# Inner products over two 64x64 blocks at once, and a compact masked product, in a triangular inverse

## The edit

The inner products take two 64x64 blocks of `M` (128 columns) as one stationary side, and move only the changed columns of the two blocks of `XT` (2 x 32). The PSUM bank then holds, for each of the two row halves `k`, the products with both blocks' columns, of which those of block `k` are used. The masked product reads only those, in four instructions of 64 partitions x 256 elements instead of two of 128 x 512, and stores them side by side (`T1half`); the outer products read them from there as contiguous columns.

```diff
-        XTpairs, T1pairs = (area(at, 4 * NT, 2, CH) for at in (A_GQ + 2048, A_TR + 2048))
+        XTpairs = area(A_GQ + 2048, 4 * NT, 2, CH)
+        T1half = area(A_TR + 2048, 4 * NT, 2, CH // 2)
+
+        def halves(x, v, second):
+
+            return x.rearrange("p k (s h z) -> p k s h z", h=2, z=2 ** (v + 1))[:, :, :, second, :]
...
-                def inner_products(dr):
+                def inner_products(dr, v):
 
                     for n in range(8):
                         g, u = 2 * dr + n // NT, n % NT
-                        for c, k in ((0, 0), (1, 1), (0, 1), (1, 0)):
-                            mm = pe.matmul(bank[2 * dr + c][rows[k], CH * n:CH * (n + 1)], M[rows[c], g, 2 * u + k, :],
-                                           XT[rows[c], g, 2 * u + k, :], start=True, stop=True)
+                        for c in range(2):
+                            mm = pe.matmul(bank[2 * dr + c][:, CH * n:CH * (n + 1)],
+                                           M[rows[c], g, 2 * u:2 * u + 2, :].rearrange("p k n -> p (k n)"),
+                                           halves(XTpairs[rows[c], 8 * dr + n, :, :], v, 1 - dr), start=True, stop=True)
                     mm.then_inc(s.lv_mm1.up, 1)
...
                         for c, k in ((0, 0), (1, 1), (0, 1), (1, 0)):
-                            right = T1pairs[rows[k], 8 * dr + n, c:c + 1, :]
                             mm = pe.matmul(bank[2 * dr + k][rows[c], at], X[rows[k], g, 2 * u + c, :],
-                                           changing(right, v, 1 - dr)[:, 0], start=True, stop=True)
+                                           T1half[rows[k], 8 * dr + n, c, :], start=True, stop=True)
...
                     v.wait_ge(*s.lv_mm1(2 * q + dr + 1))
+                    z = 2 ** (q + 1)
                     for c in range(2):
-                        v.tensor_tensor(T1pairs[:, 8 * dr:8 * dr + 8, c, :],
-                                        bank[2 * dr + c][:, :].rearrange("p (x n) -> p x n", n=CH),
-                                        gmask(dr, 3 + q), ALU.mult).then_inc(s.lv_T1.up, 1)
+                        for k in range(2):
+                            kept = gmask(dr, 3 + q)[rows[k]].rearrange("p x (s h z) -> p x s h z", h=2, z=z)[:, :, :, 1 - dr, :]
+                            ins = v.tensor_tensor(
+                                T1half[rows[k], 8 * dr:8 * dr + 8, c, :].rearrange("p x (s z) -> p x s z", z=z),
+                                bank[2 * dr + c][rows[k], :].rearrange("p (x k s z) -> p x k s z", x=8, k=2, z=z)[:, :, k],
+                                kept, ALU.mult)
+                        ins.then_inc(s.lv_T1.up, 1)
```

More of the change, by code:

```diff
@@ L1224, in level_in @@
                         first_level(dr)
-                    inner_products(dr)
+                    inner_products(dr, v)
                     inverse_transposes(2 * dr, v)
```

## The computation

```python
kb = kc * bc[..., None]
m = jnp.where(strict, jnp.einsum("nbhid,nbhjd->nbhij", kb, kc) * decay, 0.0)
eye = jnp.eye(C, dtype=m.dtype)                      # C = 64
t_inv = jnp.linalg.solve(eye + m, jnp.broadcast_to(eye, m.shape))
u = t_inv @ (vc * bc[..., None])
w = t_inv @ (kb * jnp.exp(G)[..., None])
```

## Baseline

| what | value |
|---|---|
| time, median of 3 runs | 2139.97 us (2137.65 to 2142.11) |
| profiled execution: span | 2140.2 us |
| TensorE matmul busy | 2075.1 us (97%), 14758 records |
| VectorE busy | 1568.6 us (73%) |
| ScalarE busy | 1150.2 us (54%) |
| inverse, layer 0 (244.76 to 296.00): matmul / VectorE busy | 43.76 / 31.36 us of 51.24, granted clock 0.97 |
| inverse, layer 1 (1139.30 to 1186.10): matmul / VectorE busy | 39.04 / 26.78 us of 46.80, granted clock 0.97 |
| DMA share in both stretches | 0.01 and 0.02 |

### Its profile

The page is one execution under the profiler, slowest core; times in us unless marked ns, Lnnn a source line. Parts: engine busy times, 40 slices in busy tenths (PEclk is TensorE's granted clock), DMA queues, the critical chain, the costliest instruction groups (busy, mean ns, idle before and its releaser), DMA issues. The chain is left out here.

```text
span 2140.2 us, 36023 instructions
## 1 busy us (share of the span) xinstructions
PE 2075.1 (97%) x14758; PEld 1719.5 (80%) x14758; DVE 1568.6 (73%) x2201; ACT 1150.2 (54%) x1581; POOL 143.6 (7%) x118
## 2 busy tenths in 40 slices
PE   8999899999999999998998999999999999999997
PEld 5887687888888888877876899788888888888886
DVE  4546665889567555447466667699999999999998
ACT  4253433332432222234544345588888888888886
POOL 0013520000000000000045100100000000000000
PEclk9999999999999999998999999999999999999999
DMA  6700034454254544412000544599999999999995
GB/s 265 269 21 2 3 121 158 177 202 170 81 222 181 210 180 193 181 62 105 34 1 4 218 177 158 205 395 383 376 378 374 394 375 382 384 381 383 376 410 196
DMA packets 68486, 470.13 MB, mean 220 GB/s; under 512 B 7712, under 2 KB 8672, under 8 KB 14048
## 3 DMA queue, kind: packets, MB, share of 16 engines
q1 hardware_dynamic: 62464, 441.62, 53.4%
q10 hardware_dynamic: 4704, 21.98, 2.7%
q0 software_dynamic: 1152, 4.19, 0.5%
HBM read 455.15 MB, written 12.62 MB: 219 GB/s over the span
## 5 line engine op out<-in xcount | busy, mean ns | idle before, releaser
L2464 DVE TENSOR_TENSOR wsp_l<-ring,wsp_h 128x1024 fp32r<-128x1024 f32 x528 | 643.3, 1223 | 47.0 <-ACT wsp_h L1574 11.9
L1574 ACT CAST wsp_h<-ring 128x1024 fp32r<-128x1024 f32 x528 | 555.3, 1054 | 135.2 <-PE bank L718 79.3
L716 PE MATMUL bank<-wsp_h,xTs_h 128*128 128x512 f32 x704 | 282.5, 401 | 1.2 <-issue 0.8
L718 PE MATMUL bank<-wsp_h,xTs_l 128*128 128x512 f32 x704 | 275.4, 391 | 0.0
L717 PE MATMUL bank<-wsp_l,xTs_h 128*128 128x512 f32 x704 | 274.0, 389 | 0.0
L2094 ACT CAST dsp_h<-ring 128x1024 fp32r<-128x1024 f32 x66 | 69.2, 1048 | 244.3 <-PE bank L1449 172.7
L3071 DVE TENSOR_TENSOR dsp_l<-ring,dsp_h 128x1024 fp32r<-128x1024 f32 x66 | 80.9, 1225 | 145.5 <-ACT dsp_h L2094 145.2
L1342 PE MATMUL bank<-u_hi,gsp_h 128*128 128x512 f32 (+1 forms) x512 | 174.1, 340 | 0.0
L1342 PE MATMUL bank<-u_hi,gsp_l 128*128 128x512 f32 (+1 forms) x512 | 172.0, 336 | 0.0
L1342 PE MATMUL bank<-x_lo,gsp_h 128*128 128x512 f32 (+1 forms) x512 | 172.0, 336 | 0.0
L2370 DVE SCALAR_TENSOR_TENSOR products<-ring,cond_rows 128x1024 bf16<-128x1024 f32 x128 | 156.4, 1222 | 5.0 <-DVE dsp_l L3071 0.5
(11 more groups left out here) (399 smaller groups left out, 4109.6 us busy)
## 6 DMA issues: line engine op xcount, KB each, us to landing
ring<-in_moe_tiles_dram SPq DMA_DIRECT2D x264, 1024.0 KB, 6.9
ring<-in_ada_tiles_dram SPq DMA_DIRECT2D x48, 1024.0 KB, 4.8
ring<-in_ffn_tiles_dram SPq DMA_DIRECT2D x33, 1024.0 KB, 6.8
ring<-in_gate_tiles_dram SPq DMA_DIRECT2D x32, 1024.0 KB, 6.8
ring<-in_in_tiles_dram SPq DMA_DIRECT2D x22, 1024.0 KB, 4.8
arena<-in_branch_tiles_dram ACTq DMA_DIRECT2D x8, 1024.0 KB, 7.5
ring<-in_out_tiles_dram SPq DMA_DIRECT2D x8, 1024.0 KB, 4.8
x_rows<-arena SPq DMA_DIRECT2D x1, 3584.0 KB, 16.0
```

Source lines behind the costliest of these rows:

```text
L716: pe.matmul(o, xTs[0][:, kk, :], whi[:, k, :], start=(kk == 0), stop=False)
L718: mm = pe.matmul(o, xTs[1][:, kk, :], whi[:, k, :], start=False, stop=(kk == KD - 1))
L1574: act.copy(wsp[0][:, g % 4, :], half_slot(MOE0, g)).then_inc(s.gq_o.up, 1)
L2464: v.tensor_tensor(wsp[1][:, g % 4, :], half_slot(MOE0, g), wsp[0][:, g % 4, :], ALU.subtract).then_inc(s.gq_pt.up, 1)
```

## Expected

The prediction took TensorE, waiting for instructions, to bound the inverse; ten levels at about 0.9 us saved each, 9 us in all, gave 2131 us, with 2123 to 2139 us in 8 of 10 cases.

## Timing with the edit

New time over old: 1.0031, so close to no change.

The changed kernel took 2143.33 us (median of 12 runs) against 2140.01 us of the kernel before (12 runs); the ratio is 1.0031, with a 95% interval of 1.0018 to 1.0045. It is slower, by 0.3%. The ratio is larger than that of the medians (1.0016), because 2 of the 12 runs of the changed kernel took 2159 and 2162 us, at a mean granted clock of 0.987; the last experiment comes back to them.

What follows compares the result with a forecast made beforehand.

Steps and rivals of the forecast that it cites:

- TensorE sets the pace of a level: Inverse of the delta branch, five levels per layer: TensorE takes 7.84 us for a level of layer 1, VectorE waits.
- Part of a level is spent waiting for instructions, and fewer of them end that: Inverse levels: 272 pairs arrive at 29 ns each; 208 would take 6.0 us, saving about 0.9 us a level, 9 in all.
- A set's time goes by the number of its instructions, about 18 ns a pair: Inner products of the inverse: 64 matmul records take 1.13 to 1.16 us, the same for 64 moving columns as for 32.
- A wide set takes about 1.05 us: Inner products of the inverse: 32 records with 128-column stationary sides and 64 moving columns should take about 1.05 us.
- Moving fewer columns gives nothing: Inner products of the inverse: a set of 64 records takes as long with 32 moving columns as with 64.
- Four masked instructions take 1.4 to 1.7 us instead of 1.29, and are covered: VectorE's masked products in the inverse: longer, but covered by transposes and the other direction's outer products (2.1 us).
- The strongest way to slower: Inverse: wide sides don't overlap between row halves, a set takes 1.7 us, costing 11 us, 2151 us; slower at all: 0.08.

Runs made afterwards that it cites:

- the last experiment: The changed kernel with 128 instead of 64 moving columns in each inner product: 2144.97 us (5 runs), ratio 1.0036 to the kernel before.

## Looking back

### Why the prediction was right or wrong

The forecast was 2131 us, faster by 0.4%; the kernel became slower by 0.3%. The main cause is the width of the stationary side: a set of 32 matmul records with 128-column sides takes 2.00 us, where 64 records with 64-column sides took 1.16. With 20 sets that is 17 us more on the engine that sets the pace, and the change gives back less than that. With the narrow inner products put back alone, the compact masked product kept, the kernel took 2139.88 us beside 2139.27 of the kernel before (ratio 1.0004, 0.9995 to 1.0014).

Point by point:

- **TensorE sets the pace of a level.** Right. In the changed kernel its rows follow one another almost without a gap through the middle levels.
- **Part of a level is spent waiting for instructions, and fewer of them end that.** Right, in mechanism and in size. With half of the narrow products left out, so that a set has 32 records as in the change, the waits put down to "issue" fell from 9.0 to 1.8 us in the two inverses, three middle levels of layer 1 together shrank from 24.12 to 20.88 us (23.87 in the kernel before, 24.84 in the changed one), and the kernel took 2131.20 us, 8.7 less than with all of them and 8.1 less than the kernel before. The forecast had 9. The Trainium skill, page "Runtime: NRT & Kernel Launch", section "Instruction fetch mechanics", says that instructions come in blocks of 256 and that fetching them is mostly hidden. Here it isn't: the kernel before waited 5.5 us on "issue" in the inverse of layer 1, and between its waits at 1157.20 and 1161.30 us lie 127 pairs of weight load and matmul (15, 8 and 104), 254 instructions, which fits such blocks. So does the count of packets in the instruction queue, 119 before and 114 after: 5 fewer for 1280 instructions fewer.
- **A set's time goes by the number of its instructions, about 18 ns a pair.** Wrong. A set of 32 narrow records, in two quarters of the array, took 1.15 us, the same as 64 in four quarters. What counts is the 16 records that each quarter takes in, 59 ns apart. The level that this was worked out from has 276 pairs and not 272, as its first burst of transposes has 12 records; that changes the sum by little.
- **A wide set takes about 1.05 us.** This is the step that failed. It rested on a neighbouring stage, the scores of the retention mixer, where eight records with 128-column sides and 256 moving columns took 1.13 us: two row halves overlap, so a record with 64 columns was taken to need a quarter of the time. The overlap is real: with the two halves no longer alternating, a set took 3.39 us instead of 2.00. But in the scores the records of one half start 216 ns apart, and in the wide sets 112 ns apart (both but for the first step) whether 32, 64 or 128 columns are moved (1.98, 2.00 and 2.06 us a set). So the moving sets the pace at 256 columns, and up to 128 the side alone does: 112 ns a record in each row half, against 59 for a 64-column side in each quarter of the array. The hint stood in the profile of before: one weight load of 64 columns had a median of 135 ns, one of 128 columns (the scores) 186. Two blocks in one instruction thus take about twice as long as one, and nothing is left of the halved count; the old form even had four quarters at work side by side. By the Trainium skill, page "TensorE: Matmul & The Clock Gate", section "LDWEIGHTS (loading the stationary operand)", the load goes by columns, whatever the rows, columns / 1.2 in ns. That is an estimate of 107 ns for 128 columns and 53 for 64, and this trace roughly agrees, with 112 and 59.
- **Moving fewer columns gives nothing.** The forecast took a set to be as long with 32 moving columns as with 64 and counted on no gain from them. Right: half the moving columns left a wide set at 1.98 us.
- **Four masked instructions take 1.4 to 1.7 us instead of 1.29, and are covered.** Nearly right: 1.74 us, at no cost clear of the noise in the run with this part alone. But in the first level of each layer they are not covered: TensorE waited 1.18 us for VectorE where it had waited 0.6, in that run and in the changed kernel. At the last level, where nothing covers them, TensorE waited 0.8 us for VectorE where it had waited 0.8 us for ScalarE.
- **The strongest way to slower** was, by the forecast, a set of 1.7 us because the row halves would not overlap, 2151 us in all. The set was even longer, for another reason, and the sum forgot what the vanished waits give back.

The rows of the kernel before behind the 127 pairs, and the instruction queue before and after, are these:

```profile
1157.20 0.46 PE L1185 MATMUL bank<-arena 64*64 64x64 f32 x15 [0.28 <-issue]
1157.59 1.09 PE L572 MATMUL bank<-consts,arena 128*128 128x128 f32 x8
```

```profile
q8 instruction: 119, 1.95, 0.3%
```

```profile
q8 instruction: 114, 1.87, 0.3%
```

Why 17 us more became 3 to 5: between the run with the narrow products and the changed kernel the inverse of both layers grew from 90.14 to 92.57 us in one profile and to 93.29 in another, not by 16.8. The starts of TensorE's records in the first two of these profiles say where the other 14.4 us are. Waits on "issue" hold 9.0 of them (3.7 in layer 0 and 5.3 in layer 1 with the narrow products, none with the wide ones). Another 2.6 are waits for VectorE and ScalarE that the longer sets cover, 1.8 of them for VectorE's first products of the second direction. About 3 are gaps within sets, too short for the profile to name a wait: with the narrow products one set took 1.53 us instead of 1.16, because its 29th record came 0.27 us after the 28th, and that 28th was the 128th pair since the last wait on "issue". TensorE's supply of instructions and its work overlap: the level took the longer of the two before, and the change exchanged the one for the other.

What stays open: the medians differ by 3.3 and 5.0 us in the two comparisons, and the profiles place only a part of that. The inverse grew by 2.4 and 3.2 us against the run with the narrow products, but by 0.8 and 1.6 against the profile of the kernel before (91.74 us), which had the clock at half for 3.4 us of layer 0 and for the last 1 us of layer 1. Outside the inverse these profiles took 2047.8 to 2050.3 us in no order (2048.5 before; 2047.8 and 2050.0 with the change; 2050.3 with the narrow products), so they can't say whether the rest lies there. And 4 of 22 executions of the changed kernel took 2159 to 2162 us with a mean granted clock of 0.987 or 0.988, which none of the 47 of the kernel before did. In a profiled run with wide sides and 32 moving columns the clock stood at half for 24 us inside the inverse, which costs about half of that; that the same happened in those four was not seen, as none of them was profiled.

### What to carry to other kernels

Joining two small stationary blocks into one wide one saves instructions, not time on the array: in this kernel a short f32 matmul cost what the wider of its two operands cost, the stationary columns or the moving ones, per row half. Price it so, and compare that with what the small blocks do side by side. A rate read from a neighbouring stage holds only while the same operand binds; 256 moving columns say nothing of 64. Where an engine waits for its instructions, fewer of them are worth about as much as the waits, and lengthening the ones that are left eats that up.

### What the runs showed of the hardware that was not expected

- A set of 16 products (32 records) with 64x128 f32 sides took 1.98, 2.00 and 2.06 us with 32, 64 and 128 moving columns, and 3.39 us with 64 columns and all of one row half ahead of the other. But for the first step of a set and the change from one half to the other, the records of one row half started about 112 ns apart in each of these; with 256 moving columns it was 216 ns.
- With 64x64 sides, 32 records in two quarters of the array took 1.15 us, and 64 records in four quarters 1.16 us: 59 ns a record in a quarter.
- In the kernel before, TensorE's waits on "issue" in the inverse came after 127 or 128 pairs of weight load and matmul, or after twice as many, in both layers.
- The clock could fall to half within the inverse though TensorE was busy nearly all the time: in the run with 32 moving columns from about 254.6 us, after TensorE had waited for VectorE twice (1.05 and 1.18 us), and it stayed there for 24 us of work without a gap. In the changed kernel, with the same two waits and 64 moving columns, it stayed at full speed in both profiles. In layer 0 of the kernel before it fell after a wait of 1.81 us on "issue", for about 3 us; with the compact masked product alone it stayed at full speed after a wait of 1.52 us at the same place.
